# Column sums of the modulation chunks, turned and added on VectorE before TensorE closes them

## The diff under test

`fold_columns` on VectorE turns each 32x32 square of `ada_acc` and adds along rows of 32, which leaves a 128x32 array of partial sums. `folded_sums` on TensorE adds the four groups of 32 partitions with `fold`, a 128x32 matrix built once at the start from the identity: four products with a moving operand of eight columns. `fold_columns` stands at the head of VectorE's `fast_tile`, and the next chunk's first piece waits for it instead of for TensorE. Chunks 0 and 1 keep the old form.

```diff
+        col_sums, fold = small[:, 4:36], small[:, 36:68]
...
                 if q < 2:
-                    if not (isinstance(m, int) and m == 2):
-                        dve.wait_ge(ada_sum, m)
+                    if m > 2:
+                        dve.wait_ge(cols_ready, m - 1)
...
+            def fold_columns(m):
+
+                dve.wait_ge(half_used, 2 * KT * (m - 1))
+                if m > 2:
+                    dve.wait_ge(ada_sum, m)
+                nc.vector.transpose(ada_acc[:], ada_acc[:]).then_inc(acc_turned, 1)
+                dve.wait_ge(acc_turned, m - 1)
+                nc.vector.tensor_reduce(out=col_sums, in_=ada_acc[:].rearrange("p (b r) -> p b r", r=P // 4), axis=AX.X,
+                                        op=ALU.add).then_inc(cols_ready, 1)
...
+                if summed_in(f, t) is not None:
+                    fold_columns(summed_in(f, t))
                 dve.wait_ge(p1_kept, k + 1)
                 dve.wait_ge(hs_used, n + 2)
                 nc.vector.tensor_tensor(u2_b, u2_b, ps[b + 1][:], ALU.add).then_inc(tile_step, 1)
...
+            dve.wait_ge(const_ready, 4)
+            nc.vector.tensor_reduce(out=fold, in_=ident[:].rearrange("p (q c) -> p c q", q=4), axis=AX.X,
+                                    op=ALU.add).then_inc(cols_ready, 1)
             x_copy(1)
...
+            def folded_sums(m):
+
+                pe.wait_ge(cols_ready, m)
+                for q in range(4):
+                    rows = slice(q * P // 4, (q + 1) * P // 4)
+                    mm = nc.tensor.matmul(sum_cols(m)[rows, :], fold, col_sums.rearrange("p (j q) -> p q j", q=4)[:, q, :],
+                                          start=True, stop=True, skip_group_check=True)
+                mm.then_inc(ada_sum, 1)
...
                 product(n + 1, T2, b + 1, True)
                 if summed_in(f, t) is not None:
                     pe.wait_ge(tile_step, step(f, t - 1, C10))
-                    column_sums(summed_in(f, t))
+                    folded_sums(summed_in(f, t))
```

More of the change, by code:

```diff
@@ L106, in build_program @@
         heads2 = sb("heads2", [P, 2])
[L107 to L110, removed]
+        small = sb("small", [P, 80])
+        rs_col, x_ss, x_rs = small[:, 0:4], small[:, 4:4 + TT], small[:, 4 + TT:4 + 2 * TT]
+        col_sums, fold = small[:, 4:36], small[:, 36:68]
         with ExitStack() as st_:
@@ L337, in build_program @@
         ada_sum = sem("ada_sum")
+        acc_turned = sem("acc_turned")
+        cols_ready = sem("cols_ready")
         mod_ready = sem("mod_ready")
@@ L2025, in _ @@
             act.wait_ge(ms_done, 6)
-            nc.scalar.activation(rs_col[:], ps[4][:, 0:4], ACT.Ln, bias=eps_c[:, 0:1], scale=1.0 / D).then_inc(ln_ready, 1)
+            nc.scalar.activation(rs_col, ps[4][:, 0:4], ACT.Ln, bias=eps_c[:, 0:1], scale=1.0 / D).then_inc(ln_ready, 1)
             act.wait_ge(ln_ready, 8)
-            nc.scalar.activation(rs_col[:], rs_col[:], ACT.Exp, scale=-0.5).then_inc(rstd_ready, 1)
+            nc.scalar.activation(rs_col, rs_col, ACT.Exp, scale=-0.5).then_inc(rstd_ready, 1)
             act.wait_ge(rstd_ready, 8)
@@ L2793, in first_units @@
                 mm.then_inc(unit_done, 1)
+            def folded_sums(m):
[5 more added lines that the diff above has]
+                mm.then_inc(ada_sum, 1)
             def column_sums(m):
[L2797 to L2800, removed]
+                pe.wait_ge(ada_used, KT + (KT - 1) * m)
                 acc = acc_of(m)
```

## The computation

```python
c_act = jax.nn.silu(c)                            # (1, 1024)
mod = c_act @ w_ada[l] + b_ada[l]                 # w_ada[l]: (1024, 9 * 1024)
(sh1, sc1, gt1, sh2, sc2, gt2, sh3, sc3, gt3) = jnp.split(mod, 9, axis=-1)
u = modulate(rmsnorm(h, ffn1_norm[l]), sh1, sc1)
h = h + 0.5 * gt1[:, None, :] * swiglu(u, ffn1_w_in[l], ffn1_w_out[l])
# then the token mixer with sh2, sc2, gt2 and a second swiglu with sh3, sc3, gt3
```

## Baseline

| what | value |
|---|---|
| median time of three runs | 2162.16 us |
| span of the profiled execution | 2157.7 us |
| TensorE, matrix instructions | 2121.0 us busy, 98% |
| VectorE | 1343.2 us busy, 62% |
| ScalarE | 837.9 us busy, 39% |
| GpSimd | 1372.1 us busy, 64% |
| mean granted clock of TensorE | 0.996 |
| chain that ended last, by engine | PE 66%; DVE 10%; POOL 9%; DMA 7%; issue 4% |

### Profiler output for the unedited kernel

One profiled execution on the slowest core, in us unless ns is written; L12 is line 12 of the kernel. 1 busy time (PEld: TensorE's weight loads), 2 busy tenths in 40 slices (PEclk: granted clock), 3 DMA queues, 4 the chain that ended last, 5 costly groups with the idle time before them and its releaser, 6 DMA issues.

```text
span 2157.7 us, 28281 instructions
## 1 busy us (share of the span) xinstructions
PE 2121.0 (98%) x10297; PEld 1745.3 (81%) x10297; DVE 1343.2 (62%) x2042; ACT 837.9 (39%) x1563; POOL 1372.1 (64%) x1085
## 2 busy tenths in 40 slices
PE   8999999999999999999999999999999999999998
PEld 7887888887888778887788888888788888888887
DVE  6966676678966821288566663534865444459955
ACT  7432222234445433344544453114423333334444
POOL 7887878778964787532321132336878878769942
PEclk9999999999999999999999999999999999999999
DMA  7245545558333323300111013411242333365333
GB/s 284 61 162 160 188 152 170 177 166 308 92 103 110 126 86 119 89 11 1 40 40 30 21 40 119 165 49 49 83 153 93 107 103 117 103 244 182 97 99 116
DMA packets 227611, 248.88 MB, mean 115 GB/s; under 512 B 10367, under 2 KB 154898, under 8 KB 227218
## 3 DMA queue, kind: packets, MB, share of 16 engines
q1 hardware_dynamic: 227330, 246.81, 35.5%
q10 hardware_dynamic: 144, 0.26, 0.0%
HBM read 191.98 MB, written 55.05 MB: 114 GB/s over the span
## 4 chain that ended last, share of the span: by engine, by line
PE 66%; DVE 10%; POOL 9%; DMA 7%; issue 4%; SPq 2%; ACT 1%; DVEq 0%; ACTq 0%; POOLq 0%
PE ps L2873 18%; PE ps L2754 16%; PE ps L3025 15%; PE ps L2884 5%; DMA ada_half<-in_w_ada 4%; PE ps L2829 4%; POOL w_lo L1210 3%; PE ps L3259 2%; DVE x_op L2250 1%; PE ps L3224 1%; DMA w_raw<-in_ffn_w_in 1%; SPq L927 1%; PE ps L3141 1%; DVE ada_acc L2066 1%; PE ps L3091 1%
## 5 line engine op out<-in xcount | busy, mean ns | idle before, releaser
L2873 PE MATMUL ps<-t,w_hi 128*128 128x512 f32 x1280 | 396.7, 391 | 3.9 <-POOL w_lo L1210 3.1
L1210 POOL TENSOR_TENSOR w_lo<-w_raw,w_hi 128x512 fp32r<-128x512 f32 x240 | 350.9, 1474 | 56.0 <-ACT w_hi L1526 55.3
L3025 PE MATMUL ps<-x_op,w_hi 128*128 128x512 f32 x1208 | 373.5, 390 | 3.8 <-DVE x_op L2250 2.5
L1526 ACT ACTIVATE w_hi<-w_raw 128x512 fp32r<-128x512 f32 x240 | 142.8, 624 | 407.3 <-POOL w_raw L1296 175.6
L2873 PEld LDWEIGHTS ps<-t,w_hi 128*128 128x128 f32 x1280 | 238.6, 188 | 58.4 <-POOL w_lo L1210 4.2
L3025 PEld LDWEIGHTS ps<-x_op,w_hi 128*128 128x128 f32 x1208 | 226.0, 188 | 54.6 <-POOL w_lo L1210 4.6
L1210 POOL TENSOR_TENSOR w_lo<-q,w_hi 128x512 fp32r<-128x512 f32 x132 | 198.4, 1512 | 102.5 <-ACT w_hi L1526 102.5
L1177 POOL TENSOR_SCALAR w_hi<-w_raw 128x1024 fp32r<-128x1024 f32 x41 | 44.3, 1080 | 323.2 <-PE ps L2754 267.9
L2873 PE MATMUL ps<-t,w_lo 128*128 128x512 f32 x640 | 249.2, 389 | 0.0
L3025 PE MATMUL ps<-x_op,w_lo 128*128 128x512 f32 x604 | 235.0, 389 | 0.0
L2250 DVE TENSOR_TENSOR x_op<-x_raw,x_op 128x512 fp32r<-128x512 f32 x154 | 184.2, 1210 | 74.5 <-ACT x_op L1536 73.4
(11 more groups left out here) (405 smaller groups left out, 4441.7 us busy)
## 6 DMA issues: line engine op xcount, KB each, us to landing
w_raw<-in_ffn_w_in SPq DMA_DIRECT2D x88, 512.0 KB, 4.2
hid_dram<-hid_raw SPq DMA_DIRECT2D x154, 256.0 KB, 5.2
x_raw<-hid_dram SPq DMA_DIRECT2D x154, 256.0 KB, 2.7
ada_half<-in_w_ada SPq DMA_DIRECT2D x112, 256.0 KB, 2.8
w_raw<-in_w_in SPq DMA_DIRECT2D x41, 512.0 KB, 3.9
q<-in_ffn_w_out SPq DMA_DIRECT2D x6, 1536.0 KB, 9.5
ada_full<-in_w_ada SPq DMA_DIRECT2D x16, 512.0 KB, 13.2
gate_dram<-h SPq DMA_DIRECT2D x12, 512.0 KB
```

The costliest lines, as they stand in the source:

```text
L1210: nc.gpsimd.tensor_tensor(lo, src, hi.bitcast(F32), ALU.subtract).then_inc(hs_ready, 1)
L1526: nc.scalar.activation(hs_place(n)[0], src, ACT.Copy).then_inc(wa_high, 1)
L2873: mm = nc.tensor.matmul(ps[bank][:], w[i], x[:, k, :], start=(first and k == 0 and q == 0), stop=(k == 3 and q == 2), skip_group_check=True)
L3025: mm = nc.tensor.matmul(ps[down_bank(p) + m][:], w[:, tile(m)], x_op[:, n % 3, x, :], start=(p in (0, 1, 3) and k == 0 and q == 0), stop=( ...
```

## On the chip

New time over old: 1.0069, so slower.

| | before | after |
|---|---|---|
| median time | 2162.16 us | 2176.78 us |
| lowest and highest of five runs | 2161.5, 2164.35 us | 2174.66, 2180.75 us |
| span of the profiled execution | 2157.7 us | 2178.9 us |
| its mean granted clock of TensorE | 0.996 | 0.989 |

The ratio of after to before is 1.0069, 95% interval 1.0055 to 1.0082: slower by 14.6 us in the medians. The two profiled executions differ by more, 2178.9 - 2157.7 = 21.2 us. 21.2 - 4.0 - 2.6 = 14.6. What follows from the two traces adds up to the 21.2.

What follows compares the result with a forecast made beforehand. The prediction took TensorE, busy for 98% of the span, to bound the kernel. Four losses of 7.4 us and three of 5.6 make 46 us, less 5 us for vanishing waits, giving 2203 us, between 2186 and 2218.

Steps and rivals of the forecast that it cites:

- The main cause: At the sums of chunks 2 to 8, TensorE would wait for turn and reduction queued on VectorE behind the previous tile's subtractions.
- the multiplication: Over chunks 2 to 8: four losses of 7.4 us behind odd tiles and three of 5.6 behind even ones make 46 us.
- The allowance for waits that vanish elsewhere: In these tiles, other engines catch up while TensorE waits, so its small waits elsewhere vanish: 5 us taken off.
- The prices: Per chunk: turn and reduction on VectorE at 1.28 us each, about 2.57 together; four small products on TensorE about 0.85 us.
- half of the old 1.70: TensorE's sums per chunk: four products in place of eight, estimated at about 0.85 us instead of 1.70.
- The strongest way to the other side: Chains feeding TensorE gain as much per pause as it loses; only shorter sums count: some 6 us off, 2156 us.
- GpSimd's traffic might stretch the new operations: At turn and reduction on VectorE: GpSimd's traffic may lengthen them, adding a few microseconds.

## Looking back

### Why the prediction had the direction right and the size wrong

**The main cause is as forecast.** The change made TensorE's sums of a chunk wait for a turn and a reduction on VectorE, which stand in its queue behind the subtractions of the tile before. The old sums also waited for VectorE, but for work ahead of those subtractions: at chunk 2 it ended at 171.4, 2.4 us before the sums. TensorE, 98% busy before, now waits for the reduction. The trace after shows seven such waits, 28.9 us in all, the first of 8.00 us where before there was none. It was taken away alone: with TensorE taking up the four small products three products later, and nothing else changed, the kernel took 2156.58 us, 0.9964 of the kernel before instead of 1.0069. VectorE's additional work is not the cause: with two reductions as long as turn and reduction on VectorE and the old sums on TensorE, the kernel took 2161.96 us, 0.9984 of the kernel before (0.9971 to 0.9997).

**The step that failed is the multiplication.** The prediction found 7.4 us for a chunk behind an odd tile and 5.6 us for one behind an even tile from the places of the two engines in the kernel before, and then said "four and three of these make 46 us". At the first chunk TensorE went on 6.8 us later than before, near the 7.4 forecast; that its tile lost just 7.4 us is partly luck, since half clock behind the wait is in it. The sum over seven was 28.6 us, and without the lowered clock, which the prediction did not have, about 17.5. The lag of VectorE behind TensorE is not a fixed length to be paid seven times. In the tile before the sums VectorE waits for the weight pieces that DMA brings. At chunk 3, before and then after (start, us; in brackets the idle time before and what ended it):

```profile
232.00 0.75 DVE L2066 SCALAR_TENSOR_TENSOR ada_acc<-ada_half,c_act,ada_acc 128x512 f32<-128x512 f32 x1 [5.61 <-DMA ada_half<-in_w_ada]
```

```profile
232.66 1.11 DVE L2067 SCALAR_TENSOR_TENSOR ada_acc<-ada_half,c_act,ada_acc 128x512 f32<-128x512 f32 x1 [2.76 <-DMA ada_half<-in_w_ada]
```

TensorE is 5.6 us late there, but VectorE takes the piece up only 0.66 us late, and has waited 2.76 us for it instead of 5.61. Its last subtraction comes 1.05 us later than before, so that TensorE meets the reduction nearly done. In the same way VectorE's last subtraction is 3.9, 5.3, 7.5 and 10.0 us late at chunks 4 to 7, where TensorE's tile starts 7.5, 10.8, 9.7 and 14.2 us late. At chunk 8, in the second network, both are 12.6 us late: the lag is whole again, and the wait is 8.00 us, the tile's loss 9.4. A run shows the same: with the new sums at chunks 3, 5 and 7 alone, so that no reduction holds TensorE ahead of chunk 3, the wait there is 6.33 us where the whole change has 1.71, and 4.86 us at chunk 5 where it has 0.92. Chunk 7 has a second reason: in the kernel before, its lag was already 1.7 us shorter than at chunk 3 (477.42 against 476.98, not 239.08 against 236.90).

Between 90 and 500 us VectorE's waits for the pieces fell, and its waits for TensorE's products rose from 11.6 to 64.6 us. Of either sort the largest row, before and then after (us in total, times, longest; L2283 is not the same addition in the two kernels):

```profile
DVE ada_acc L2066 <- DMA ada_half<-in_w_ada: 109.9, 36, 8.2
DVE bufs L2283 <- PE ps L2873: 4.4, 4, 2.0
```

```profile
DVE ada_acc L2067 <- DMA ada_half<-in_w_ada: 49.9, 24, 6.5
DVE bufs L2283 <- PE ps L2895: 30.4, 14, 4.3
```

In the kernel after VectorE thus waits longer for TensorE than for the pieces. What sets the time at which a piece lands was not tried.

**A term was missing, on the other side.** After the waits at chunks 2, 3, 4, 6 and 8 the granted clock was 0.50, the lower of TensorE's two levels (1.2 instead of 2.4 GHz), for the first 3 to 6 us of work; by the windows of those stretches, length times (1 - granted clock), this cost about 11 us, an estimate, in a pair of profiled executions that differ by 21.2. With idle products in the waits the clock stayed at 1.00 at four of the five, and the ratio fell from 1.0069 to 1.0042 (the intervals overlap a little). The Trainium skill has this in "TensorE: Matmul & The Clock Gate", section "HAM oscillation — how this bites in real kernels": the kernel told of there waits for DMA between bursts of products, starts each burst at the lower clock, and pays half of the time spent there. The trace agrees: 0.52 to 0.59 granted in the stretches behind the waits, matrix instructions of 0.63 us where 0.39 is usual. The waits of that kernel are longer than the 1.71 us behind which the clock was low here.

**The allowance for waits that vanish elsewhere** was 5 us; 8.1 us were given back in the tiles between the chunks. In sum, the forecast of 46 - 5 us became 28.6 + 0.7 (lost ahead of chunk 2) - 8.1 = 21.2 us in the profiled pair, and 14.6 in the medians.

**The prices were close.** Turn and reduction took 1.23 and 1.22 us where 1.28 each was put in. The small products took 0.25 to 0.30 us, not the 0.85 that half of the old 1.70 gave. They load stationary operands of 32 columns, 0.126 us each in the median, where those of 128 columns took 0.192; what part of the difference that makes was not taken apart.

**The strongest way to the other side**, that the chains that feed TensorE repay all of its pauses, did not happen with the sums at this place. The 6 us named there for the shorter sums fit the kernel that takes the small products up three products later: it was 7.7 us faster than the kernel before (interval 4.8 to 10.8).

What stays open is the difference between the profiled pair (21.2 us) and the medians (14.6). The five executions after have mean granted clocks of 0.989 to 0.993 and spans of 2172.9 to 2178.9 us, but what decides how long the clock stays low in one execution was not tried.

### What to carry to other kernels

Moving work off the engine that bounds the kernel helps only if its result is ready where that engine asks for it: look in the trace for when the new producer comes free, not only for how busy it is, and if it comes late, let the bounding engine ask later. A lag between two engines, read from the trace before, prices a wait that stands alone. Where the late engine is held by something else, such as transfers, a wait uses up part of the lag of the next (8.00 us, then 1.71); far behind, the lag can be whole again (8.00 us at chunk 8). A wait of TensorE can cost more than its length, since its clock can be at half when the work goes on (here some 11 us beside 28.9 us of waits).

### What the hardware showed that was not expected

The granted clock was at 0.50 behind waits of 8.00, 1.71, 4.39, 5.41 and 8.00 us, and stayed at 1.00 around those of 0.92 and 0.45 us. Even a wait of 1.71 us thus cost as much again in clock, 1.7 us. With the new sums at chunks 3, 5 and 7 alone, the clock stayed at 1.00 around a wait of 1.58 us; what tells these apart was not tried.

Turn and reduction took the same time at all seven chunks (1230 to 1236 ns, and 1219 to 1221 ns), whether GpSimd was at work through all of it (chunks 3, 5 and 7) or through about half of it or less (chunks 2, 4, 6 and 8). Subtractions with two operands in SBUF, on half as many elements, took 0.68 to 0.69 us in some places and, but for one, 1.60 to 1.78 in the others. At 262.38 GpSimd had nothing running when such a subtraction began, and it took 0.68 us, though a GpSimd operation began at 262.46; at 260.79 one that had begun at 260.17 was under way, and it took 1.67 us. That GpSimd's traffic might stretch the new operations, as the prediction feared, did not happen. The Trainium skill says in "SBUF — State Buffer", section "SBUF: two separate sides", that VectorE and GpSimd contend for a port pair when VectorE's operation has two inputs in SBUF; these durations agree with it, and turn and reduction have one input each, though no run here took GpSimd's work away.
